# Four landing buffers in the old place of the residual, token rows squared from the banks, and a new order of norm tiles and evictions

**Trace summary.** One profiled execution on the slowest core, in us unless ns is written; L12 is line 12 of the kernel. 1 busy time (PEld: TensorE's weight loads), 2 busy tenths in 40 slices (PEclk: granted clock), 3 DMA queues, 4 the chain that ended last, 5 costly groups with the idle time before them and its releaser, 6 DMA issues.

```text
span 1002.1 us, 16254 instructions; the slowest of 8 cores (993.4 to 1002.1 us)
## 1 busy us (share of the span) xinstructions
PE 949.5 (95%) x6298; PEld 827.9 (83%) x6298; DVE 642.2 (64%) x981; ACT 498.4 (50%) x843; POOL 136.3 (14%) x151
## 2 busy tenths in 40 slices
PE   3999999999999999988999999999998997999997
PEld 2899999999999999978745899999985665655665
DVE  5733444333443456483377888888889987768886
ACT  5422332112232322234466576556657777668776
POOL 6300000000000044723000500000338000000000
PEclk9999999999999999998999999999999999999999
DMA  7445333333333332416230698877767999948995
GB/s 242 128 104 128 85 84 106 87 90 83 100 85 97 96 98 75 119 43 147 74 122 1 203 303 233 239 215 226 220 183 238 346 324 343 315 151 268 344 322 191
DMA packets 50603, 171.83 MB, mean 171 GB/s; under 512 B 6128, under 2 KB 9072, under 8 KB 50528
## 3 DMA queue, kind: packets, MB, share of 16 engines
q1 hardware_dynamic: 49488, 167.75, 56.0%
q0 software_dynamic: 1040, 3.05, 1.1%
HBM read 168.10 MB, written 1.63 MB: 169 GB/s over the span
## 4 chain that ended last, share of the span: by engine, by line
PE 78%; DVE 10%; DMA 5%; ACT 4%; issue 2%; SPq 0%; ACTq 0%; DVEq 0%
PE ps L447 19%; PE ps L448 18%; PE ps L449 18%; PE ps L454 10%; DVE wsplit L427 5%; PE ps L455 4%; DMA raw_spare<-in_w 3%; ACT wsplit L415 2%; DVE sp L532 1%; PE ps L1143 1%; PE ps L1152 1%; PE ps L1129 1%; DMA x<-in_x 1%; PE ps L806 1%; PE ps L1132 1%
## 5 line engine op out<-in xcount | busy, mean ns | idle before, releaser
L427 DVE TENSOR_TENSOR wsplit<-raw,wsplit 128x1024 fp32r<-128x1024 f32 (+1 forms) x175 | 216.7, 1257 | 31.3 <-ACT wsplit L415 31.1
L447 PE MATMUL ps<-sp,wsplit 128*128 128x264 f32 x736 | 211.8, 288 | 19.0 <-DVE wsplit L427 15.9
L415 ACT ACTIVATE wsplit<-raw 128x1024 fp32r<-128x1024 f32 (+1 forms) x175 | 178.8, 1041 | 79.8 <-PE ps L449 75.6
L448 PE MATMUL ps<-sp,wsplit 128*128 128x264 f32 x736 | 209.6, 285 | 0.0
L449 PE MATMUL ps<-sp,wsplit 128*128 128x264 f32 x736 | 209.6, 285 | 0.0
L427 DVE TENSOR_TENSOR wsplit<-raw_spare,wsplit 128x1024 fp32r<-128x1024 f32 x128 | 157.3, 1257 | 18.6 <-ACT wsplit L415 18.2
L447 PEld LDWEIGHTS ps<-sp,wsplit 128*128 128x128 f32 x736 | 139.7, 190 | 21.6 <-issue 15.2
L454 PE MATMUL ps<-sp,wsplit 128*128 128x416 f32 x472 | 144.1, 370 | 3.0 <-DVE sp L532 2.1
L448 PEld LDWEIGHTS ps<-sp,wsplit 128*128 128x128 f32 x736 | 139.8, 190 | 0.1
L449 PEld LDWEIGHTS ps<-sp,wsplit 128*128 128x128 f32 x736 | 139.0, 189 | 0.0
L415 ACT ACTIVATE wsplit<-raw_spare 128x1024 fp32r<-128x1024 f32 x128 | 130.3, 1051 | 10.8 <-DMA raw_spare<-in_w 10.8
(11 more groups left out here) (257 smaller groups left out, 1519.5 us busy)
## 6 DMA issues: line engine op xcount, KB each, us to landing
raw<-in_w SPq DMA_DIRECT2D x180, 512.0 KB, 4.9
raw_spare<-in_w SPq DMA_DIRECT2D x128, 512.0 KB, 9.5
x<-in_x SPq DMA_DIRECT2D x4, 528.0 KB, 10.1
l_park<-tab SPq DMA_DIRECT2D x1, 1024.0 KB, 12.3
kx<-krf POOLq DMA_DIRECT2D x2, 512.0 KB, 5.6
raw<-in_w SPq DMA_DIRECT2D x3, 256.0 KB, 3.5
w_bias<-l_park SPq DMA_DIRECT2D x16, 48.0 KB, 4.3
c_latT<-in_c_latT POOLq DMA_DIRECT2D x1, 512.0 KB, 4.6
```

The source lines that it names most:

```text
L415: nc.scalar.activation(hi, raw_, ACT.Copy).then_inc(w_hi, 1)
L427: nc.vector.tensor_tensor(lo, raw_, hi.bitcast(F32), ALU.subtract).then_inc(w_lo, 1)
L447: nc.tensor.matmul(out, w[0], xx[1], start=first, stop=False)
L448: nc.tensor.matmul(out, w[1], xx[0], start=False, stop=False)
```

**Timings so far.**

| what | value |
|---|---|
| median of 3 runs | 1009.12 us (1005.27 to 1037.45) |
| profiled execution: its own time | 1003.91 us |
| its span, slowest core (all: 993.4 to 1002.1) | 1002.1 us |
| TensorE matmul busy | 949.5 us (95%) |
| VectorE busy | 642.2 us (64%) |
| ScalarE busy | 498.4 us (50%) |
| GpSimd busy | 136.3 us (14%) |
| HBM read | 168.10 MB |

**Task.**

```python
D_MODEL, SEQ, DEC_BATCH, DEC_SEQ, CHUNK, FFN_DIM = 1024, 512, 8, 16, 64, 2816

for layer in range(2):
    x = x + 0.5 * swiglu(rms_norm(x, ffn_norm1), gate, up, down)
    h = rms_norm(x, mix_norm)
    x = x + (mla_mixer(h) if layer == 0 else window_attention(h @ w_q, kv_k, kv_v) @ w_o)
    x = x + 0.5 * swiglu(rms_norm(x, ffn_norm2), gate, up, down)
    if layer == 0:
        kv_k, kv_v = split(rms_norm(x, kv_norm) @ w_kv_shared)   # 1024 x 512
y = rms_norm(x, final_norm)

def rms_norm(x, g):
    return x * rsqrt(mean(x * x) + 1e-6) * g
def swiglu(x, w_gate, w_up, w_down):
    return (silu(x @ w_gate) * (x @ w_up)) @ w_down
```

**Patch.** Four landing buffers `raw_x` are laid over the old place of `x`. They take the four pieces from `X_FROM` = 178 (the fifteenth of `ffn2`) on, once, after every reader of `x` is done, and are not used again; GpSimd's writes to that place wait for the last of the four to be split. ScalarE squares the token rows straight from the two PSUM banks, in halves, and does so after all four units of `kv` and after two more split pieces (`FFN2_EARLY`, 167 and 168); VectorE's copies to `x_tok` move behind the splits of the first gate and up pieces of `ffn2`. In the output projection and in the second `down` half of each full FFN, the norm tile of the unit before comes ahead of the next unit's copy on ScalarE, and ahead of the next unit's split and product on VectorE.

```diff
@@ -132,23 +132,27 @@
...
 
-SPARE = 7
+SPARE, X_SPARE = 7, 4
...
+X_FROM = FIRST["gate", 2, 0] + 14
 RAW_SLOT, RAW_BEFORE, LANDED = [], [], []
 _order = [(k, None, 0) for k in range(RAW)]
 for _p in range(PIECES):
     if _p == DEEP_FROM:
         _order = [(RAW + k, None, 0) for k in range(SPARE)] + _order
+    if _p == X_FROM:
+        _order = [(RAW + SPARE + k, None, 0) for k in range(X_SPARE)] + _order
     _slot, _before, _count = _order.pop(0)
     RAW_SLOT.append(_slot)
     RAW_BEFORE.append(_before)
     LANDED.append(_count + 1)
-    _order.append((_slot, _p, _count + 1))
+    if _slot < RAW + SPARE:
+        _order.append((_slot, _p, _count + 1))
 
 def ahead(name, u):
...
     assert max(col, at["hid"] + 2 * HID_SLOTS * WT) <= spare_at[3] and len(spare) == SPARE
+    spare += [place(f"raw_x{k}", at["x"] + k * PIECE, PIECE) for k in range(X_SPARE)]
+    assert X_SPARE * PIECE <= DT * T
...
             sp.wait_ge(stored, 16 * 2)
+        if p == X_FROM:
+            sp.wait_ge(n_lo, NORM_BASE["ffn2"] + DT)
+            sp.wait_ge(tok_mm, 2)
+            sp.wait_ge(sum_mm, SUM_BASE["kv"] + 1)
         sp.dma_start(raw(p)[:, cols_of(p)], a["w"][p][:, cols_of(p)]).then_inc(landed[RAW_SLOT[p]], 16)
@@ -691,10 +701,10 @@
             for d in range(DT):
                 if d:
                     pieces_hi(act, ("down", i, n), d)
+                if n == 1 and after and d:
+                    norm_hi(act, after, d - 1)
                 if i == 1:
                     act_half(act, GROUP["down", i, n] + d)
-                if n == 1 and after and d:
-                    norm_hi(act, after, d - 1)
             if n == 1 and after:
                 norm_hi(act, after, DT - 1)
                 continue
             dve_hidden(dve, i, SEG if n == 0 else FT - 1)
             for d in range(DT):
-                pieces_lo(dve, ahead(("down", i, n), d))
+                if n == 1 and after and d:
+                    norm_lo(dve, after, d - 1)
+                if n == 0 or not after or d < DT - 1:
+                    pieces_lo(dve, ahead(("down", i, n), d))
                 for h, (b, e) in enumerate(cols):
...
-                if n == 1 and after and d:
-                    norm_lo(dve, after, d - 1)
             if n == 1 and after:
                 norm_lo(dve, after, DT - 1)
+                pieces_lo(dve, ahead(("down", i, n), DT - 1))
@@ -1239,19 +1251,21 @@
     def act_out_proj(act):
         for d in range(DT):
             pieces_hi(act, "wo", d)
-            act_half(act, GROUP["wo"] + d)
             if d:
                 norm_hi(act, "ffn1", d - 1)
+            act_half(act, GROUP["wo"] + d)
         norm_hi(act, "ffn1", DT - 1)
 
     def dve_out_proj(dve):
         for d in range(DT):
-            pieces_lo(dve, ahead("wo", d))
+            if d:
+                norm_lo(dve, "ffn1", d - 1)
+            if d < DT - 1:
+                pieces_lo(dve, ahead("wo", d))
             g = GROUP["wo"] + d
             nc.vector.tensor_tensor(x[:, d, W0:T], dve_product(dve, g, WT), x[:, d, W0:T], ALU.add).then_inc(evicted, 1)
-            if d:
-                norm_lo(dve, "ffn1", d - 1)
         norm_lo(dve, "ffn1", DT - 1)
+        pieces_lo(dve, ahead("wo", DT - 1))
 
     def pool_out_proj(pool):
 
...
@@ -1279,9 +1295,11 @@
             act_half(act, GROUP["kv"] + u)
             for d in (2 * u, 2 * u + 1):
                 norm_hi(act, "ffn2", d)
-            if u == 2:
-                tok_square(act, "ffn2")
-                act_table(act, ACT.Silu)
+        for p in FFN2_EARLY:
+            piece_hi(act, p)
+        for h in range(2):
+            tok_square_half(act, "ffn2", h)
+        act_table(act, ACT.Silu)
 
     def dve_kv(dve):
         for u in range(4):
@@ -1292,9 +1310,7 @@
...
-            for h in range(2 if u == 2 else 0):
-                dve.wait_ge(tok_mm, h + 1)
-                nc.vector.tensor_copy(x_tok[:, lot(h, 512)], ps[0:CT, TOK_BANKS[h], :]).then_inc(tok_in, 1)
+        pieces_lo(dve, FFN2_EARLY)
         tok_root(dve, "ffn2")
 
     def tok_ready(eng, s, h):
-        if s == "ffn2":
-            eng.wait_ge(tok_in, 2)
-        elif s == "ffn3":
+        if s == "ffn3":
             eng.wait_ge(evicted, OUT[GROUP["swao"] + h + 1])
         else:
...
-        tok_ready(act, s, h)
-        nc.scalar.activation(junk[:, lot(h, 512)], x_tok[:, lot(h, 512)], ACT.Square, accum_out=tok_stat[:, n, 3 + h:4 + h]).then_inc(tok_sq, 1)
-        act.wait_ge(tok_sq, 2 * n + h)
+        if s == "ffn2":
+            act.wait_ge(tok_mm, h + 1)
+        else:
+            tok_ready(act, s, h)
+        src = ps[0:CT, TOK_BANKS[h], :] if s == "ffn2" else x_tok[:, lot(h, 512)]
+        nc.scalar.activation(junk[:, lot(h, 512)], src, ACT.Square, accum_out=tok_stat[:, n, 3 + h:4 + h]).then_inc(tok_sq, 1)
+        act.wait_ge(tok_sq, 2 * n + h + 1)
         if h == 0:
             nc.scalar.activation(tok_stat[:, n, 5:6], tok_stat[:, n, 3:4], ACT.Identity, bias=eps[0:CT, :], scale=1.0 / D).then_inc(tok_part, 1)
         else:
-            act.wait_ge(tok_part, n)
+            act.wait_ge(tok_part, n + 1)
             nc.scalar.activation(tok_stat[:, n, 1:2], tok_stat[:, n, 4:5], ACT.Sqrt, bias=tok_stat[:, n, 5:6], scale=1.0 / D).then_inc(tok_std, 1)
 
@@ -1455,7 +1466,9 @@
         for kind, c in OWN_ORDER:
             n = CHUNK_COLS[c]
             if kind == "gu":
-                pieces_hi(act, ("gate", i, c))
+                for p in ahead(("gate", i, c), 0):
+                    if p not in FFN2_EARLY:
+                        piece_hi(act, p)
                 g = GROUP["gate", i, c]
                 act.wait_ge(tok_rstd, TOK_NORMS.index(s) + 1)
                 act.wait_ge(mm_done, g + 1)
@@ -1484,8 +1497,11 @@
         for kind, c in OWN_ORDER:
             n = CHUNK_COLS[c]
             if kind == "gu":
-                pieces_lo(dve, ahead(("gate", i, c), 0))
+                pieces_lo(dve, [p for p in ahead(("gate", i, c), 0) if p not in FFN2_EARLY])
                 pieces_lo(dve, ahead(("up", i, c), 0))
+                for h in range(2 if (i, c) == (2, 0) else 0):
+                    dve.wait_ge(tok_mm, h + 1)
+                    nc.vector.tensor_copy(x_tok[:, lot(h, 512)], ps[0:CT, TOK_BANKS[h], :]).then_inc(tok_in, 1)
                 g = GROUP["up", i, c]
                 dve.wait_ge(mm_done, g + 1)
         pool.dma_start(w_vc[:, :], a["c_v"]).then_inc(swa_in, 16)
         nc.gpsimd.tensor_copy(w_kc[:, :, WIN:SKEYS], kv[:, 0:2, BAND:WT]).then_inc(wk_new, 1)
+        wait_lo(pool, X_FROM + X_SPARE - 1)
         for g in range(KVH):
```

More of the change, by code:

```diff
@@ L345, in program @@
     x_in = [sem(f"x_in{k}") for k in range(4)]
-    landed = [sem(f"w_landed{k}") for k in range(RAW + SPARE)]
+    landed = [sem(f"w_landed{k}") for k in range(RAW + SPARE + X_SPARE)]
     w_hi, w_lo = sem("w_hi"), sem("w_lo")
@@ L1272, in pe_kv @@
                     last.then_inc(tok_mm, 1)
+    FFN2_EARLY = range(FIRST["gate", 2, 0] + 3, FIRST["gate", 2, 0] + 5)
     def act_kv(act):
```

**Outcome.** Change in run time: +0.47%.

The change made the kernel slower: 1012.11 us median (1009.1 to 1081.26, 16 runs) against 1007.73 us (1004.21 to 1098.36, 16 runs), a ratio of 1.0047 with a 95% interval of 1.0029 to 1.0064, or about 4.7 us. The profiled execution has a span of 1011.1 us on its slowest core (1002.2 to 1011.1; before 993.4 to 1002.1). The forecast was 998 us, with 989 to 1007. Some executions of every kernel run longer with the cores of a die at a lower granted clock; medians are over all executions, ratios and their intervals over the others.

A forecast was written before the change was run, and what follows sets the result against it. TensorE was taken to bound the kernel nearly everywhere, starving twice where the change acts. Savings of 6.5 us from its losses, 1.5 from clock and about 0.5 from norm tiles made 8.5 off 1005 to 1009: 998 us, range 989 to 1007.

The forecast's parts named there:

- Norm tiles ahead of evictions bring about 0.5 us: At the two small boundaries, norm tiles moved ahead of evictions were to save about 0.5 us.
- The way to slower that the prediction named: Norm tiles ahead of splits and copies chain the projections' units, some 1 us in each of 24: 1030 us; chance 0.03.
- The four buffers give 6.2 us of lead, and it comes off the end of ffn2: In the 745 to 760 us gap, 2.1 MB start early; the 6.2 us lead shortens ffn2's end, at most 7.8 us.
- TensorE waits 5.0 us at the end of ffn2 behind a split that waits for a landing: At ffn2's end TensorE waits 5.0 us for the token update, behind a landing-bound split; DMA queue holds the chain 16.89 us.
- The gap between K/V projection and first gate: Between K/V projection and first gate, TensorE waits 4.0 us for a split piece because ScalarE stops for the token rows.
- The clock: Clock of 0.77 in 850 to 865 us costs up to 3.5 us; with the wait gone, 1.5 come back.
- lead and gap: TensorE's own losses, 4.0 us in 745 to 760 and 4.7 in 835 to 850, are 8.7; 6.5 were to be saved.

**Why the prediction was wrong.**

The change was forecast to save 8.5 us, for a time of 998 us, and cost about 4.7 (1012.11 us against 1007.73).

**What sets the outcome.** In the output projection and the last half of the second FFN, VectorE now does the norm tile of the unit before first, ahead of the weight split and the product. That tile needs ScalarE's part, and ScalarE's part needs the residual update that VectorE made a moment ago, so each unit runs through both engines in series: ScalarE's norm tile 0.47 us, VectorE's 0.43, split 1.67, joint add 0.36, update 0.38, with VectorE idle for 0.61 us. Of the 0.76 us that a unit grew, 0.61 are this idle time and 0.12 a split of 1.67 us instead of 1.55. The update came every 3.31 us instead of 2.55 in the output projection, and every 3.74 and 4.87 instead of 2.96 and 4.50 in the FFN. That made the two stages 3.5 and 4.9 us longer by the median of the cores. TensorE stood idle in them for 7.7 us instead of 1.6 on every core, and behind the waits its granted clock fell from 2.4 to 1.2 GHz for a while (0.79 over 577 to 585 us on core 2, 1.00 before), which cost 1.7 to 3.5 us more, worked out from the granted clock. Put into the kernel before alone, this order made the same two stages 3.5 and 4.9 us longer; taken out of the changed kernel, it brought the ratio from 1.0047 to 0.9933 (0.9888 to 0.9977). This is shown for the order; how the loss parts into waits and clock is read from the traces.

**Norm tiles ahead of evictions bring about 0.5 us.** This is the step that failed, and it decided the sign. It looked at the two boundaries, where a norm tile is awaited last, and not at the eight units ahead of them, where no wait showed because VectorE was the engine that set the pace: in the old order it ran without a pause at 2.54 us a unit, while TensorE needs some 2.4 (8 pairs of matmuls, one each 0.30 us). The matmuls of a unit don't wait for VectorE at once, as a product goes to the next of seven banks; the debt falls due at the next boundary, in two waits of 2.7 and 1.2 us at the start of the second FFN.

**The way to slower that the prediction named** was this one, each unit waiting for the one before. It said 1 us in 24 units and 1030 us. It was right in its mechanism and too large in size: 0.76 us a unit in the output projection, 0.4 to 0.8 in the second FFN, and nothing in the first FFN, where a unit takes 7.97 us before and after. The 3% it was given were for a loss of over 2%; the loss that came is 0.5%.

**The four buffers give 6.2 us of lead, and it comes off the end of ffn2.** Failed. With the buffers alone the ratio was 1.0002 (0.9977 to 1.0026). The free DMA time of 745 to 760 us lay ahead of 753 us, and the buffers can't be filled then: they are the residual's own place, whose last reader is the norm tile at the end of the K/V projection. The first load into them went out at 753.34 us, against 753.46 for that piece without them; against the end of the K/V projection that is 1.1 us later. And a buffer used once lends its lead for one round: sixteen loads later the ring has twelve slots as before, and SyncE stood for 6.6 us. With the squares from the banks in both kernels the buffers changed the K/V projection and `ffn2` together from 114.4 to 114.7 us.

**TensorE waits 5.0 us at the end of ffn2 behind a split that waits for a landing.** Right only in part. In the changed kernel ScalarE waited for landings in 760 to 865 us for 0 to 1.5 us on a core (1.1 to 14.1 before), and TensorE's wait was still 2.6 or 2.7 us on every core: VectorE splits the two first pieces of window attention before the token update, whether they have landed or not. At most 2.4 us of the 5.0 were the landing's. The 5.0 were one core's, too: before, the wait was 2.6 to 5.3 us on the eight cores, and with the four buffers alone 2.8 to 5.5. With the order of norm tiles put back in the changed kernel it was 2.6 to 5.1 us again. So what shortened it was not the buffers but the time lost ahead of `ffn2`; that the loads ran on in that time is the likely reason and is not shown.

**The gap between K/V projection and first gate.** Right. 4.0 us before, 1.5 after; the K/V stage is 5.3 us shorter where the norm tiles' order is left alone. ffn2 then takes 2.1 us longer, as it starts with what is left of the gap; against the end of the K/V projection piece 182, the nineteenth of `ffn2`, goes out at 7.5 us instead of 5.1. Together 3.1 us came off (117.5 to 114.4), with a ratio of 0.9965 (0.9945 to 0.9984) when the squares from the banks, the early splits and the later copies were put into the kernel before alone. Which of the three did it was not tried apart.

**The clock.** 1.5 us were to come back behind ffn2. Window attention took 42.4 us before and 42.5 after, and the granted clock of 850 to 865 us lay at 0.77 to 0.89 on the eight cores of the changed kernel, behind the 2.6 us wait: nothing came back. That a new wait elsewhere would cost clock was not in the sum, and it did, 1.7 to 3.5 us in the output projection and the second FFN, where none was lost before.

In sum: 6.5 us for lead and gap became 3 us, 1.5 for the clock became none, and 0.5 for the norm tiles became a loss of 8.4: 5.4 us in all, where the times say 4.7 (2.9 to 6.4). With VectorE's split put ahead of its norm tile again, and the rest of the change kept, the kernel took 1002.75 us against 1012.39 of the kernel before beside it, ratio 0.9939 (0.9918 to 0.9960).

**What to carry to other kernels.**

Before a step is moved forward in an engine's program, ask which engine it waits for and what that one waits for: if the answer is the instruction that this engine has just done, the move puts a round trip into every unit, and independent work (here the 1.2 us split) must stand between the two. An engine that never idles in the trace and sets the pace of a stage is where such a trip is paid in full, though the wait appears on another engine at the next boundary. A buffer that is used once lends its lead until the ring comes round, and is worth only what idle transfer time lies behind its last reader.

**What the runs showed of the hardware.**

A 128x1024 split took 1.21 us on VectorE when GpSimd was idle, and mostly 1.55 (old order of norm tiles) or 1.65 to 1.67 us (new order) in the output projection beside GpSimd's squares and sums. In the kernel with the split first it mostly took 1.21 us there too, while GpSimd's square beside it took 1.45 us instead of 0.53. Which of the two gets longer depended on which came first. GpSimd, after (core 2), and in the kernel with the split first (core 3):

```profile
569.50 0.53 POOL L572 TENSOR_TENSOR sq<-x 128x208 f32<-128x208 f32 x1 [1.85 <-DVE x L1266]
570.12 0.85 POOL L575 TENSOR_TENSOR acc<-acc,sq 128x208 f32<-128x208 f32 x1
```

```profile
567.63 1.45 POOL L572 TENSOR_TENSOR sq<-x 128x208 f32<-128x208 f32 x1 [0.31 <-DVE x L1266]
569.16 0.65 POOL L575 TENSOR_TENSOR acc<-acc,sq 128x208 f32<-128x208 f32 x1
```

The Trainium skill, SBUF — State Buffer, section "Who interferes with whom", states that a VectorE instruction with two inputs in SBUF contends with a GpSimd instruction that reads SBUF, and that whichever issues first keeps the port pair while the other blocks. The trace agrees on who pays: the split, begun at 567.48, ahead of the square at 567.63, kept its 1.21 us, and behind a sum begun at 570.12 it took 1.67.

The change also moved GpSimd's eight bias additions. They now wait for VectorE's later copies to `x_tok` and for the splits of the four pieces in the residual's old place; either part of the change alone moves them, from 5.8 or 6.8 us behind the end of the K/V projection, on seven of the cores, to between 21 and 25 us. In the changed kernel they lay at 782 to 794 us, on core 2, and six splits beside them took 9.03 us; two splits just ahead took 1.22 us each:

```profile
779.26 1.22 DVE L437 TENSOR_TENSOR wsplit<-raw_x,wsplit 128x1024 fp32r<-128x1024 f32 x1
780.39 1.22 DVE L437 TENSOR_TENSOR wsplit<-raw_spare,wsplit 128x1024 fp32r<-128x1024 f32 x1
...
782.59 9.03 DVE L437 TENSOR_TENSOR wsplit<-raw_spare,wsplit 128x1024 fp32r<-128x1024 f32 x6
```

They slowed the splits before as well (1.62 us each beside them). Some 3 us behind the last of them TensorE has a gap of 0.5 us on all cores that only the kernels with the buffers show. With the squares alone the additions lie nearly as late and the gap isn't there, so their place alone doesn't make it; its cause is open.
